# Own rows first in x's order, residual rows copied on the chip, index matrices computed on the chip

## The edit

The 512 rows of x come in another order: the core's own 64 first, then 8 after them, the 8 before them, and the rest. GpSimd copies the residual rows out of the first tile of x. It makes the differences of column and partition with iota, and from them the identity and the pair matrix. VectorE makes the distances from those differences and four more columns of the parameters. GpSimd copies the own rows' scales. The loads of identity, distances, pair matrix and residual rows are gone, and so is the small matmul. Keys are rotated in place. The rotary and pooling tables follow the new order.

```diff
-OWN = slice(HALO, HALO + TOK)
+OWN = slice(0, TOK)
...
-             + ["own", "qm", "gate_r", "qmT"] + [f"mt{t}{c}" for t in range(MT) for c in range(2)] + ["gate_p"]
+             + ["qm", "gate_r", "qmT"] + [f"mt{t}{c}" for t in range(MT) for c in range(2)] + ["gate_p"]
...
-        qm_nat = placed("qm_nat", S)
+        steps_off = qm_nat = placed("qm_nat", S)
...
+        places = par[:, 3 * KD + 4 + 2 * HEADS:]
...
                 sp.dma_start(x_nat[:, t, :], x_rot[t * P:(t + 1) * P, :]).then_inc(rows_in[t], 16)
             load_blocks("k")
-            sp.dma_start(dist[:, :], dist_d).then_inc(dist_in, 16)
             sp.dma_start(cos[0:P // 2, :], cos_d).then_inc(rope_in, 16)
             sp.dma_start(sin[P // 2:P, :], sin_d).then_inc(rope_in, 16)
             load_blocks("qm")
             for t in range(MT):
                 sp.dma_start(mem_nat[:, t, :], mem[t * P:(t + 1) * P, :]).then_inc(rows_in[TT + t], 16)
-            for dst, src in ((band[0:NEAR, :], band_d), (grp[:, :], grp_d), (pair[:, :], pair_d)):
+            for dst, src in ((band[0:NEAR, :], band_d), (grp[:, :], grp_d)):
...
             for stage in list(STAGES)[2:]:
                 if stage == "out":
 
                     sp.wait_ge(GT_ready, 4)
-                    for dst, src in ((xh[:, :], x_half), (gain_rows[:, :], gain_rows_d), (sel[:, :], sel_d)):
+                    for dst, src in ((gain_rows[:, :], gain_rows_d), (sel[:, :], sel_d)):
                         sp.dma_start(dst, src).then_inc(final_in, 16)
...
-        LATE, FINAL = 3 * 16, 3 * 16
+        LATE, FINAL = 2 * 16, 2 * 16
...
-            pe.wait_ge(ident_in, 16)
+            pe.wait_ge(ident_set, 1)
             for t in range(TT):
                 turn_rows("xt", t, x_nat, rows_in[t], 16)
...
-            pe.wait_ge(rms_set, 1)
-            open_bank("own")
-            for half in range(2):
-                last = pe.matmul(psum("own")[half * TOK:(half + 1) * TOK, 0:2], ident[:, OWN], rms[:, 0:2],
-                                 start=True, stop=True)
-            last.then_inc(full("own")[0], 1)
             pe.wait_ge(near_ready, 1)
             project("qm", own)
             project("gate_r", own)
...
+            pe.wait_ge(pair_set, 1)
             open_bank("norm2")
             pe.matmul(psum("norm2")[:, 0:2], pair[:, :], ssq2[:, :], start=True, stop=True)\
...
-            act.dma_start(ident[:, :], ident_d).then_inc(ident_in, 16)
             act.dma_start(par[:, :], params).then_inc(params_in, 16)
...
             act.wait_ge(*full("qm"))
-            act.wait_ge(own_set, 1)
+            act.wait_ge(own_set, 2)
             act.activation(qm_nat[:, :], psum("qm")[:, :], ACT.Copy, scale=own_rms[:, 0:1]).then_inc(qm_copied, 1)
...
-            dve.wait_ge(dist_in, 16)
+            dve.wait_ge(steps_set, 1)
+            for t in range(TT):
+                ins = dve.tensor_scalar(dist[:, t * TOK:(t + 1) * TOK], steps_off[:, 0:TOK], places[:, t:t + 1], None,
+                                        ALU.subtract)
+            link(ins)
             dve.wait_ge(squares_summed, TT)
             link(dve.tensor_scalar(score_div[:, :], ssq[:, 0:TT], 1.0 / (D * QK_SCALE), EPS / QK_SCALE,
...
-                dve.tensor_tensor(k_cos[:, :], psum(name)[:, :], cos[:, :], ALU.mult).then_inc(free_sem(name), 1)
+                dve.tensor_tensor(kT[:, i, :], psum(name)[:, :], cos[:, :], ALU.mult).then_inc(free_sem(name), 1)
                 dve.wait_ge(free_sem(name), BANK_OF[name][1] + 1)
                 dve.wait_ge(sin_done, i + 1)
-                dve.tensor_tensor(kT[:, i, :], k_cos[:, :], k_sin[i % 2][:, :], ALU.add).then_inc(kT_ready, 1)
-
-            dve.wait_ge(*full("own"))
-            dve.tensor_scalar(own_rms[:, :], psum("own")[:, 0:2], 1.0, None, ALU.mult).then_inc(own_set, 1)
-            dve.wait_ge(own_set, 1)
-            dve.sem_inc(free_sem("own"), 1)
-
+                dve.tensor_tensor(kT[:, i, :], kT[:, i, :], k_sin[i % 2][:, :], ALU.add).then_inc(kT_ready, 1)
+
+            dve.wait_ge(own_set, 2)
             for t in range(TT):
                 rest_of_rows(t, row_lo[:, t, :], x_nat[:, t, :], row_hi[:, t, :])
...
-            dve.wait_ge(final_in, FINAL)
+            dve.wait_ge(xh_set, 2)
             for n, c in enumerate(parts):
                 dve.wait_ge(*full(f"out{n}"))
                 dve.tensor_tensor(x1[:, c], psum(f"out{n}")[:, 0:HALF // 2], xh[:, c], ALU.add).then_inc(x1_ready, 1)
...
         def _(pool):
+            pool.iota(steps_off[:, 0:P], [[1, P]], base=0, channel_multiplier=-1, allow_small_or_imprecise_dtypes=True)\
+                .then_inc(steps_set, 1)
             pool.memset(minus_half[:, :], -0.5).then_inc(consts_set, 1)
+            pool.wait_ge(steps_set, 1)
+            pool.tensor_scalar(ident[:, :], steps_off[:, 0:P], 0.0, None, ALU.is_equal).then_inc(ident_set, 1)
+            pool.wait_ge(ident_set, 1)
+            for half in range(2):
+                ins = pool.tensor_tensor(pair[:, half * TOK:(half + 1) * TOK], ident[:, 0:TOK], ident[:, TOK:P], ALU.add)
+            ins.then_inc(pair_set, 1)
+            pool.wait_ge(pair_set, 1)
+            pool.wait_ge(rows_in[0], 16)
+            for half in range(2):
+                pool.tensor_copy(xh[half * TOK:(half + 1) * TOK, :], x_nat[OWN, 0, half * HALF:(half + 1) * HALF])\
+                    .then_inc(xh_set, 1)
+                pool.wait_ge(xh_set, half + 1)
             pool.wait_ge(consts_set, 1)
 
             def inv_sqrt(dst, src, width):
@@ -1138,6 +1149,11 @@
             for n, s in enumerate((0, TT, TT + 1)):
                 pool.wait_ge(msq_set, n + 1)
                 inv_sqrt(rms[:, s:s + 1], msq[:, s:s + 1], 1).then_inc(rms_set, 1)
+                if n == 0:
+                    pool.wait_ge(rms_set, 1)
+                    for half in range(2):
+                        pool.tensor_copy(own_rms[half * TOK:(half + 1) * TOK, :], rms[OWN, 0:2]).then_inc(own_set, 1)
+                        pool.wait_ge(own_set, half + 1)
...
 def rotated_rows(core):
 
-    return (np.arange(S) + core * TOK - HALO) % S
+
+    away = np.concatenate([np.arange(TOK + HALO), np.arange(-HALO, 0), np.arange(TOK + HALO, S - HALO)])
+    return (away + core * TOK) % S
...
-    distance = (own[None, :] - pos[:, None]).reshape(TT, P, TOK).transpose(1, 0, 2).reshape(P, TT * TOK)
...
-            rows = np.arange(lo, hi) - core * TOK + HALO
+            rows = (np.arange(lo, hi) - core * TOK) % NEAR
             band[rows, g, n] += f32(1.0) / f32(hi - lo)
-            band[n + HALO, g, n] -= f32(1.0)
+            band[n, g, n] -= f32(1.0)
...
-        "identity": np.eye(P, dtype=f32),
...
-        "distance": distance.astype(f32),
...
-        "pair": (part[:, None] % TOK == part[None, :] % TOK).astype(f32),
...
+
+        places = (rotated_rows(core) - core * TOK).reshape(TT, P).T - np.arange(P)[:, None]
         in_maps.append({
             "x_rot": np.ascontiguousarray(x[0][rotated_rows(core)]),
-            "x_half": np.ascontiguousarray(own.reshape(TOK, 2, HALF).transpose(1, 0, 2).reshape(P, HALF)),
+            "params": np.ascontiguousarray(np.concatenate([params, places.astype(params.dtype)], axis=1)),
```

More of the change, by code:

```diff
@@ L84, in used_count, with encoder_kernel @@
     return n + 1 - sum(b <= n for b in KEY_BLOCKS)
-def encoder_kernel(nc, x_rot, x_half, mem, stream, params, ident_d, cos_d, sin_d, dist_d, band_d, pair_d,
+def encoder_kernel(nc, x_rot, mem, stream, params, cos_d, sin_d, band_d,
                    grp_d, gain_rows_d, sel_d, out):
@@ L146, in encoder_kernel @@
         retT, mrgT, h2T, attT = placed("retT", S), placed("mrgT", S), placed("h2T", S), placed("attT", 256)
-        xh, x1, x2, x2g, y = (placed(n, S) for n in ("xh", "x1", "x2", "x2g", "y"))
+        x1, x2, x2g, y = (placed(n, S) for n in ("x1", "x2", "x2g", "y"))
         relu = [placed(f"relu{b}", S) for b in range(2)]
@@ L166, in encoder_kernel @@
         aT_hi, aT_lo = wk_hi[:, 2 * S:3 * S], wk_lo[:, 2 * S:3 * S]
-        placed, again = region(26)
+        placed, again = region(24)
         cos, sin = placed("cos", S), placed("sin", S)
@@ L172, in encoder_kernel @@
         swapped = [placed(f"swapped{b}", S) for b in range(2)]
-        k_cos, k_sin = placed("k_cos", S), [placed(f"k_sin{b}", S) for b in range(2)]
+        k_sin = [placed(f"k_sin{b}", S) for b in range(2)]
         mem_squares = placed("mem_squares", D)[:, :]
-        qm_nat = placed("qm_nat", S)
+        steps_off = qm_nat = placed("qm_nat", S)
         q_swap, q_cos, q_sin = (placed(n, HEADS * TOK) for n in ("q_swap", "q_cos", "q_sin"))
@@ L192, in encoder_kernel @@
         ident, pair = sb("ident", P), sb("pair", P)
-        par = sb("params", 3 * KD + 4 + 2 * HEADS)
+        xh = sb("xh", S)
+        par = sb("params", 3 * KD + 4 + 2 * HEADS + TT)
         g1, g_mem, g2 = (par[:, KD * j:KD * (j + 1)] for j in range(3))
-        pscale, logit = par[:, 3 * KD:3 * KD + 4], par[:, 3 * KD + 4:]
```

(19 more changed lines are left out.)

## The program it belongs to

```python
def reference(x, mem, ...):          # x (1, 512, 1024), mem (1, 256, 1024), float32, one layer
    h = rms_norm(x, norm1_g)
    q_r, k_r, v_r, g_r, p_in, q_m, gates = split(h @ w_in)
    o_ret = retention(rotary(q_r), rotary(k_r), v_r, decay, both directions) -> GroupNorm, silu(g_r), @ w_ret_o
    o_pool = (window means of 2/4/8/16 of p_in, less the token itself) @ w_pool_grp * pool_scale @ w_pool_o
    o_mem = softmax(q_m @ k_mem.T) @ v_mem @ w_mem_o         # k_mem, v_mem from rms_norm(mem)
    gate_r, gate_p, gate_m = split(sigmoid(gates))
    x = x + (gate_r * o_ret + gate_p * o_pool + gate_m * o_mem) @ w_out
    x = x + square(relu(rms_norm(x, norm2_g) @ w_ff1)) @ w_ff2
    return rms_norm(x, final_norm_g)
```

## The kernel as it stood

| What | Value |
|---|---|
| time, median of 2 runs | 271.13 us (270.88 to 271.39) |
| profiled execution: its own time, its span | 270.97 us, 269.3 us |
| busy: TensorE, VectorE, ScalarE, GpSimd | 213.7, 72.5, 57.1, 10.0 us |
| DMA packets | 13384, 84.47 MB, mean 314 GB/s |
| chain of waits, shares of the span | DMA 51%, PE 44%; the weight ring 51% |
| 32 transposes of x on TensorE | 7.0 us busy, idle before them 7.4 us, 5.8 us of it for the identity |

### Profiler output for the unedited kernel

How to read it: one execution, slowest core, us unless ns; L and a number is a source line. 1 busy time by engine, 2 the same in 40 slices (tenths; PEclk the granted TensorE clock), 3 DMA queues, 4 the chain that set the end, 5 groups by cost and what they waited for, 6 DMA issues and landing times.

```text
span 269.3 us, 3415 instructions; the slowest of 8 cores (266.6 to 269.3 us)
## 1 busy us (share of the span) xinstructions
PE 213.7 (79%) x1194; PEld 119.4 (44%) x1194; DVE 72.5 (27%) x143; ACT 57.1 (21%) x96; POOL 10.0 (4%) x15
## 2 busy tenths in 40 slices
PE   1759999996499999999999958775866765666581
PEld 1648773351499333898955435221221221211120
DVE  0486787842343410221630312010101000000002
ACT  2465628470444142101000011000000000000002
POOL 0010007110000000000100000000000000000001
PEclk9979999999899999999999999999999999999997
DMA  6999999999999999999999999999999999999921
GB/s 170 288 315 353 306 350 326 335 344 333 302 318 338 332 344 343 318 354 331 338 340 330 346 319 319 348 319 349 342 333 329 348 332 344 330 344 337 278 82 39
DMA packets 13384, 84.47 MB, mean 314 GB/s; under 512 B 1636, under 2 KB 2358, under 8 KB 3768
## 3 DMA queue, kind: packets, MB, share of 16 engines
q1 hardware_dynamic: 13080, 84.18, 94.1%
q10 hardware_dynamic: 288, 0.08, 0.2%
HBM read 83.99 MB, written 0.26 MB: 313 GB/s over the span
## 4 chain that ended last, share of the span: by engine, by line
DMA 51%; PE 44%; issue 1%; DVE 1%; ACT 1%; SPq 1%; POOLq 0%; DVEq 0%; ACTq 0%
DMA ring<-in_stream 51%; PE bank L348 12%; PE bank L388 7%; PE bank L389 7%; PE bank L390 7%; PE bank L421 4%; PE bank L483 3%; PE bank L364 2%; PE bank L472 1%; SPq L291 1%; DVE wk_lo L843 1%; ACT wk_hi L676 1%; PE bank L539 0%; PE bank L493 0%; PE bank L376 0%
## 5 line engine op out<-in xcount | busy, mean ns | idle before, releaser
L348 PE MATMUL bank<-ring,hidT 128*64 128x512 f32 x128 | 30.8, 601 | 16.3 <-DMA ring<-in_stream 16.3
L348 PE MATMUL bank<-ring,h2T 128*64 128x512 f32 x128 | 30.8, 601 | 13.2 <-DMA ring<-in_stream 13.1
L348 PE MATMUL bank<-ring,h_near 128*64 128x512 f32 x160 | 35.4, 594 | 1.9 <-DMA ring<-in_stream 1.9
L348 PEld LDWEIGHTS bank<-ring,hidT 128*64 128x64 f32 x128 | 9.2, 136 | 37.2 <-issue 37.2
L348 PEld LDWEIGHTS bank<-ring,h2T 128*64 128x64 f32 x128 | 9.2, 136 | 31.3 <-issue 31.3
L348 PEld LDWEIGHTS bank<-ring,h_near 128*64 128x64 f32 x160 | 11.3, 137 | 23.7 <-issue 23.6
L388 PE MATMUL bank<-hr_hi,wk_hi 128*128 128x512 f32 x32 | 13.3, 417 | 3.4 <-DVE wk_lo L843 3.3
L843 DVE SCALAR_TENSOR_TENSOR wk_lo<-ring,params,wk_hi 128x512 fp32r<-128x512 f32 x16 | 11.5, 750 | 14.8 <-ACT wk_hi L676 14.3
L676 ACT ACTIVATE wk_hi<-ring,params 128x512 fp32r<-128x512 f32 x16 | 11.1, 719 | 18.7 <-PE bank L390 9.4
L1097 DVE TENSOR_SCALAR relu<-bank 128x512 f32<-128x512 f32 x4 | 2.8, 691 | 43.8 <-PE bank L348 43.8
L1118 DVE SCALAR_TENSOR_TENSOR x<-bank,inv_ms,x 128x256 f32<-128x256 f32 x2 | 0.9, 480 | 47.0 <-PE bank L348 47.0
(11 more groups left out here) (172 smaller groups left out, 297.9 us busy)
## 6 DMA issues: line engine op xcount, KB each, us to landing
ring<-in_stream SPq DMA_DIRECT2D x75, 1024.0 KB, 24.8
x_nat<-in_x_rot SPq DMA_DIRECT2D x4, 512.0 KB, 8.1
mem_nat<-in_mem SPq DMA_DIRECT2D x2, 512.0 KB, 26.8
ring<-in_stream SPq DMA_DIRECT2D x2, 512.0 KB, 26.4
grp<-in_grp SPq DMA_DIRECT2D x1, 256.0 KB, 21.0
xh<-in_x_half SPq DMA_DIRECT2D x1, 256.0 KB
out<-y SPq DMA_DIRECT2D x2, 128.0 KB, 1.8
dist<-in_distance SPq DMA_DIRECT2D x1, 128.0 KB, 15.6
```

The costliest lines, as they stand in the source:

```text
L348: last = pe.matmul(dst[half * TOK:(half + 1) * TOK, :], lhs(k), w[:, c:c + HALF], start=k == 0, stop=k == 2 * count - 1)
```

## Timing with the edit

The kernel now needs 0.76% less time.

Over 43 runs of the new kernel and 42 of the one before, on the same chips, the ratio of the times is 0.9924 with a 95% interval from 0.9905 to 0.9943. On 271.1 us that is 2.1 us less (1.5 to 2.6). The ratio leaves out the runs in which a lower clock on some cores made the kernel slower; the medians of all runs are 270.06 and 271.77 us, 1.7 us apart.

The account below looks back on a forecast made before the run. The prediction took the weight stream on saturated DMA engines as the bound. Removed loads, 1.57 us by bytes plus 0.2 us for short rows, gave about 1.8 us: 271.13 - 1.8, so 269.3 us, range 268.3 to 270.6 us.

Parts of the forecast that it names:

- a DMA queue that is never empty: Weight stream through nearly the whole kernel: the end moves only with what the queue moves; four loads, 0.524 MB, leave it.
- priced at 1.57 us: Residual rows, distances, identity and pair matrix in the saturated DMA engines: 0.524 MB at 335 GB/s, all reaching the end.
- the allowance of 0.2 us for their short rows: Removed loads on the DMA engines: rows of 512 bytes to 2 KB may cost more per byte, estimated 0.2 us more.
- The added work: GpSimd's identity, residual copies, VectorE's distances and own scales: off the path, hidden while x arrives or behind the stream.
- TensorE's transposes: Start of the kernel: they have until the first key block is there, at 15.83 us.
- A time near 274 us: Slower case: GpSimd's iota and comparisons take some 10 us or more, key matmuls slip, queue runs dry once; slower by over 2%: 0.02.

## Review

### Why the prediction was right

Predicted were 269.3 us from 271.13 us, 1.8 us less, within 268.3 to 270.6 us. Measured are 2.1 us less (ratio 0.9924, 0.9905 to 0.9943), with a median of 270.06 us. The way in which the time is saved was forecast rightly; two smaller steps were not, the size of a term and what a late start does at a lower clock.

The main cause is the one forecast: four loads of 0.52 MB in all left a DMA queue that is never empty. Shown by putting the four loads back into the new kernel and leaving all of its new work in place: 1.003 times the kernel before (0.998 to 1.007), the gain gone. Shown again by adding 1.05 MB to the new kernel: on cores at full clock it took about 3.4 us at the place of the residual rows and 3.6 us near the head of the queue, each counted from 2.1 us under the kernel before; by bytes it is 3.1 us.

The four loads, 512 KB at 335 GB/s, were priced at 1.57 us: right as a lower part. The term that was sized too small is the allowance of 0.2 us for their short rows, a guess for which no row was named. In the two traces, packets of 512 bytes to 2 KB hold the 16 engines 1.8 us less after the change (mean of 8 cores: 4.8 us before, 3.0 us after), so 0.3 us above the bytes. The last 0.2 to 0.3 us up to 2.1 us lie within the interval and were not isolated. That the forecast of 1.8 us came so close is in part luck: the guess and the unexplained rest both happened to be small. One candidate is SyncE: the loads of distances took 0.74 us to issue, and the first of the query blocks is now issued at 5.40 instead of 6.88 us; the DMA share of the first 16 us is 0.85 instead of 0.83, an average over the cores. No run here tells SyncE's time from that of the DMA engines.

The Trainium skill, "DMA: Bandwidth & Descriptors", section "Why small descriptors are slow (HBM only)", puts a fixed overhead of about 3 cycles on each packet and 32 bytes of descriptor metadata on each DMA operation, so that short rows cost more per byte. The traces agree: by the median a 512-byte row holds an engine 27 ns, 0.053 ns per byte, and an 8 KB row 309 ns, 0.038 ns per byte.

The added work was said not to lie on the path: right. Iota, identity and pair matrix are done at 2.8 us, the copies of the residual take 1.34 us together from 5.26 us on, and with the four loads put back and all that work in place the cores at full clock took 0.2 us more than in the kernel before, which is within the error.

TensorE's transposes were said to have time until the first key block is there: right at full clock, and there is more slack than that. With the identity held back to about 13 us the first key matmul came at 22.0 us instead of the 17.9 us of the kernel before (means of eight cores), and the cores at full clock still took 2.3 us less than before. With the identity at 6.1 us they took 2.5 us less.

A time near 274 us was forecast for an identity that comes after some 10 us or more, as the queue would run dry once. The mechanism was right in one case and wrong in the other. With the identity at 13 us the queue stayed full on cores at full clock. On a core at a granted clock of 0.81 the DMA engines lacked 7.7 us of work between 130 and 165 us, and the kernel took 278 us by its median. The forecast left the clock out.

### What to carry to other kernels

Where the DMA engines are busy throughout and the chain of waits goes through the weight ring, each load costs about its engine time wherever it stands, and taking it off is worth about that; an engine that starts earlier is worth nothing there as long as the queue stays full. Sum the packets' own durations in the trace rather than bytes over rate when rows are short. Judge slack ahead of a full queue at the lowest clock that the cores show, since what a core at full clock hides may come to the end on a slower one.

### What the runs showed of the hardware

TensorE's clock falls around its wait for the first key block, in both kernels. In the new kernel core 6 was idle for 3.5 us before the first key matmul. Its windows there, with the granted clock third from the end:

```profile
12.00:16.00 4.00, 0.52 (x5) 0.31 (x3) 3.07 (x6) 2.93 (x6) 0.00 (x0) 0.80 0.97 297
16.00:20.00 4.00, 4.00 (x10) 3.13 (x11) 3.08 (x8) 1.36 (x4) 1.60 (x3) 0.50 1.00 287
```

In the kernel before, where the same core was idle for 3.3 us:

```profile
12.00:16.00 4.00, 2.36 (x14) 2.12 (x12) 2.84 (x5) 2.37 (x5) 0.00 (x0) 1.00 1.00 328
16.00:20.00 4.00, 2.37 (x6) 1.92 (x7) 2.98 (x7) 2.90 (x5) 0.69 (x1) 0.63 0.99 302
```

The granted clock of 0.50 is the 1.2 GHz level; the first key matmul takes 0.77 us on this core in both kernels, and 0.47 us on cores that are still at full clock. From 16 to 20 us the clock is 0.61 in the new kernel and 0.73 before, as means of the eight cores in one execution each. Whether the earlier start costs clock is not shown. The queue stayed full there, at DMA shares of 0.97 and more.

The clock also has a level between the two. Pairs of cores (0 and 1, 2 and 3, and so on) ran at 0.81 for a hundred us and more while the other pair of the same die stayed at 1.00. The Trainium skill, "TensorE: Matmul & The Clock Gate", section "Part 1: The HAM clock gate (the "warmup" mystery)", tells of a limiter that takes a whole die to 13/16 of the clock. The level agrees with the 0.81 of the windows; that it takes the whole die does not agree with the profile of the kernel with the early megabyte, in which cores 2 and 3 have mean clocks of 0.878 and 0.874 and cores 0 and 1 of the same die 0.972 and 0.988.

A DMA's issue is not always cheap: eight loads of 64 KB in rows of 512 bytes held SyncE for 13.90 us behind a full queue, and two loads of 256 KB in rows of 2 KB, at the same place in the kernel, for 1.12 us. The cause was not isolated.
